# Moving two prompt-head steps of a decoding pass from the value phase into the key phase

### What is the reference?

```python
def mla_prompt(...):   # per block of 128 queries
    sc = (einsum(qa_b, c_kv) + einsum(qr_b, k_rope)) * MLA_SCALE
    p = softmax(where(kpos <= qpos, sc, NEG))
    return einsum('bhqk,bkc->bqhc', p, c_kv)

def fox_prompt(...):   # per block of 128 queries
    sc = einsum(q_b, k) * FOX_SCALE + cq_b[..., :, None] - cum[:, :, None, :]
    p = softmax(where(kpos <= qpos, sc, NEG))
    return einsum('bhqk,bkhd->bqhd', p, v)

def mla_sample(...):
    s_past = (einsum(q_abs, lat_past) + einsum(q_rope, kr_past)) * MLA_SCALE
    ...   # softmax over past and new, then the product with lat_past and c_kv

def fox_sample(...):
    s_past = einsum(q, k_past) * FOX_SCALE + cum_new[..., :, None] + suffix[..., None, :]
    ...   # softmax over past and new, then the product with v_past and v
```

### Which lines change?

`LOOP_UNITS` and `PK` set how many steps run before the latent phase: six in place of four. Steps 4 and 5 move from the value phase to the key phase on TensorE, VectorE and ScalarE, with steps 6 and 7 taking their places in the value phase. The rope-key rows and latent columns 0 and 1, which TensorE transposed between the scores of chunks 5 to 7, follow the scores of chunk 7. The last step's product stands behind value chunk 4 in place of the pass's end. The buffers of a step's weights and of their transposes are placed elsewhere, since three blocks of 128 columns are now needed.

```diff
--- before.py
+++ after.py
@@ -141,11 +141,10 @@
         return b * self.per[i % 2] + i // 2
 
 
-LOOP_UNITS = (["qr", "fqk", "cv", ("pt", 0), ("po", 0), ("pt", 1), ("po", 1), ("pt", 2), ("po", 2), ("pt", 3), ("po", 3), ("kr", 0)]
+LOOP_UNITS = (["qr", "fqk", "cv"] + [(u, m) for m in range(6) for u in ("pt", "po")] + [("kr", 0)]
               + [("lat", c) for c in range(4)] + [("kr", 1)] + [("lat", c) for c in range(4, 8)]
-              + [("pf", 0), ("pf", 1), ("pt", 4), ("po", 4), ("pt", 5), ("po", 5), ("pt", 6), ("pm", 0), ("pm", 1), "pn",
-                 ("po", 6), ("pt", 7), ("po", 7), "of", "om"])
-PK = 4
+              + [("pf", 0), ("pf", 1), ("pt", 6), ("po", 6), ("pt", 7), ("pm", 0), ("pm", 1), "pn", ("po", 7), "of", "om"])
+PK = 6
 
 
 def layer(nc, a, o, cst, where, h2_rows, slot_rows, y_rows, cst2, where2):
@@ -286,8 +285,8 @@
         qrTh = sb(P, plus(ZS, 512))
         cv = split(sb(PT * VH, plus(ZS, 640)), b=VH)
         qmat = split(PF[:, 0:512], b=32)
-        Pp = [ptF[:, 0:256], ptF[:, 256:512], kTs[:, 0, :], kTs[:, 1, :]]
-        ptp = [ptF[:, 512:768], ptF[:, 768:1024], kTs[:, 2, :], kTs[:, 3, :]]
+        Pp = [ptF[:, 0:384], ptF[:, 384:768], kTs[:, 0, :], kTs[:, 1, :]]
+        ptp = [ptM[:, 0:384], ptM[:, 384:768], kTs[:, 2, :], kTs[:, 3, :]]
         vnew, cnew = sb(512, plus(ZS, 896)), sb(128, plus(ZS, 1408))
         qd = lp(160)
         qa_b, qr_b = lp(HQ), lp(HQ)
@@ -803,7 +802,11 @@
                 pt_copy(1)
                 p_exp(3)
                 pt_copy(2)
+                p_exp(4)
                 pt_copy(3)
+                p_exp(5)
+                pt_copy(4)
+                pt_copy(5)
                 tb = take(("kr", 0))
                 act.activation(krTb[0], tb, ACT.Copy).then_inc(*took(("kr", 0)))
                 lat_copy(0)
@@ -812,13 +815,10 @@
                 lat_copy(4)
                 exps(KIND_F, PF)
                 lat_copy(6)
-                p_exp(4)
-                p_exp(5)
-                pt_copy(4)
                 p_exp(6)
-                exps(KIND_M, PM)
                 p_exp(7)
                 pt_copy(6)
+                exps(KIND_M, PM)
                 half_copy(("pm", 0), ptM[:, 0:512], "pv_done1")
             act.wait_ge(sem("p_exp"), 8 * NB)
             act.wait_ge(sem("p_o"), 8 * NB)
@@ -1328,15 +1328,21 @@
                 p_rows(2)
                 k_score(4)
                 p_pv(2)
+                p_score(4)
                 p_rows(3)
                 k_score(5)
                 p_pv(3)
+                p_score(5)
+                p_rows(4)
+                k_score(6)
+                p_pv(4)
+                p_rows(5)
+                k_score(7)
+                p_pv(5)
                 pe.wait_ge(sem("lat_in"), 32 * b + 32)
                 kr_rows(0)
-                k_score(6)
                 lat_cols(0)
                 lat_cols(1)
-                k_score(7)
                 pe.wait_ge(sem("suf"), b + 1)
                 for g in range(2):
                     for r in range(CJ):
@@ -1357,22 +1363,18 @@
                 lat_cols(7)
                 lat_score(3)
                 p_parts()
-                p_score(4)
-                p_score(5)
+                p_score(6)
+                p_score(7)
                 taken(("pf", 0))
                 taken(("pf", 1))
                 fox_pv(0)
                 max_rows(KIND_M)
-                p_rows(4)
+                p_rows(6)
                 fox_pv(1)
-                p_pv(4)
-                p_score(6)
-                p_rows(5)
+                p_pv(6)
                 max_cols(KIND_M)
                 fox_pv(2)
-                p_pv(5)
-                p_score(7)
-                p_rows(6)
+                p_rows(7)
                 fox_pv(3)
                 p_transposes(KIND_M, "pm", PM)
                 tb = give("pn")
@@ -1383,8 +1385,7 @@
                 tr(tb[0:NS, 0:HQ], PN[0:HQ, 0:NS])
                 given("pn", tr(tb[0:NS, HQ:2 * HQ], PN[0:HQ, NS:2 * NS]))
                 fox_pv(4)
-                p_pv(6)
-                p_rows(7)
+                p_pv(7)
                 fox_pv(5)
                 fox_pv(6)
                 taken("pn")
@@ -1399,7 +1400,6 @@
                     q = j % CJ
                     mm(O[HQ * q:HQ * q + HQ, P:2 * P], ptM[:, j * HQ:(j + 1) * HQ], lat[:, j, :], j < CJ, j >= NJ - CJ and q > 0)
                 mm(O[0:HQ, P:2 * P], pnT[0:NS, HQ:2 * HQ], cnew[0:NS, :], False, True).then_inc(sem("pv_done1"), 1)
-                p_pv(7)
                 pe.wait_ge(sem("osb"), 2 * b + 2)
                 tb = give("of")
                 given("of", tr(tb[:, 0:P], Osb[:, 0:P]))
@@ -1945,11 +1945,15 @@
                 p_largest(3)
                 k_blocks(5)
                 p_out(2)
+                p_largest(4)
                 k_blocks(6)
                 dve.wait_ge(sem("suf_sum"), 7 * b + 7)
                 dve.transpose(lfT, suf.rearrange("p a b -> p (a b)")).then_inc(sem("suf"), 1)
                 p_out(3)
+                p_largest(5)
                 k_blocks(7)
+                p_out(4)
+                p_out(5)
                 dve.wait_ge(sem("fox_all"), b + 1)
                 dve.tensor_reduce(m2[:, 0:1], ps[:, 0:1024], AX.X, ALU.max).then_inc(sem("max0"), 1)
                 lat_copy(3)
@@ -1961,17 +1965,14 @@
                 for g in range(2):
                     tb = take(("pf", g))
                     dve.transpose(ptF[:, 512 * g:512 * g + 512], tb).then_inc(*took(("pf", g)))
-                p_largest(4)
+                p_largest(6)
                 dve.wait_ge(sem("mla_scored"), 4 * b + 4)
                 dve.tensor_reduce(m2[:, 1:2], ps[:, 1024:2048], AX.X, ALU.max).then_inc(sem("max1"), 1)
-                p_largest(5)
+                p_largest(7)
                 max_all(KIND_M)
-                p_out(4)
-                p_largest(6)
-                pt_copy(5)
+                p_out(6)
                 bias(KIND_M)
-                p_out(5)
-                p_largest(7)
+                pt_copy(7)
                 tb = take(("pm", 1))
                 dve.wait_ge(sem("pv_done1"), b)
                 cp(ptM[:, 512:1024], tb).then_inc(*took(("pm", 1)))
@@ -1980,12 +1981,10 @@
                 dve.wait_ge(sem("sum_ps"), b + 1)
                 then(dve.reciprocal(rin, split(bank(7)[:, 360:364], b=2)[:, :, 0:1].rearrange("p a b -> p (a b)")))
                 dve.sem_inc(sem("pn_free"), 1)
-                p_out(6)
-                pt_copy(7)
+                p_out(7)
                 dve.wait_ge(sem("pv_done1"), b + 1)
                 ts(Osb[:, 0:P], bank(6)[:, 0:P], rin[:, 0:1], None, ALU.mult).then_inc(sem("osb"), 1)
                 ts(Osb[:, P:2 * P], bank(6)[:, P:2 * P], rin[:, 1:2], None, ALU.mult).then_inc(sem("osb"), 1)
-                p_out(7)
                 tb = take("of")
                 of = split(tb[:, 0:160], b=40)
                 then(cp(mixTs[0:64, :, bass.ds(b * NS, NS)], of[0:64, :, 0:NS]))
```

### What did one profiled run look like?

The page is one execution under the profiler, slowest core; times in us unless marked ns, Lnnn a source line. Parts: engine busy times, 40 slices in busy tenths (PEclk is TensorE's granted clock), DMA queues, the critical chain, the costliest instruction groups (busy, mean ns, idle before and its releaser), DMA issues. The chain is left out here.

```text
span 1288.1 us, 29391 instructions
## 1 busy us (share of the span) xinstructions
PE 1110.3 (86%) x12769; PEld 769.0 (60%) x12769; DVE 553.9 (43%) x1205; ACT 258.8 (20%) x618; POOL 245.2 (19%) x296
## 2 busy tenths in 40 slices
PE   2899998898978888998888889997699999999980
PEld 0444445666565656666575666455588888777750
DVE  1321046638465554748465564334322222222227
ACT  2120003222312222121312222223011111111112
POOL 3000011223141322324141321000112121111110
PEclk9999988796989789697979779997599999999995
DMA  9854543768485867849585877801699999999915
GB/s 331 321 216 170 162 151 133 276 244 322 163 331 197 316 259 266 344 160 366 181 340 200 309 277 265 271 1 69 215 328 346 317 333 327 324 327 331 332 41 206
DMA packets 129774, 324.23 MB, mean 252 GB/s; under 512 B 21221, under 2 KB 88741, under 8 KB 109058
## 3 DMA queue, kind: packets, MB, share of 16 engines
q0 software_dynamic: 28416, 165.18, 34.3%
q1 hardware_dynamic: 93346, 127.77, 29.6%
q10 hardware_dynamic: 7904, 29.73, 6.3%
HBM read 319.24 MB, written 19.65 MB: 263 GB/s over the span
## 5 line engine op out<-in xcount | busy, mean ns | idle before, releaser
L939 PE MATMUL ps<-region 128*32 128x128 f32 (+9 forms) x11572 | 955.7, 369 | 114.6 <-DVE region L1865 38.2
L939 PEld LDWEIGHTS ps<-region 128*32 128x32 f32 (+2 forms) x11572 | 639.6, 129 | 395.6 <-issue 275.0
L942 PE MATMUL ps<-region 128*128 128x128 f32 (+6 forms) x1197 | 188.6, 288 | 29.5 <-ACT region L654 12.1
L942 PEld LDWEIGHTS ps<-region 128*128 128x128 f32 (+6 forms) x1197 | 138.9, 149 | 88.0 <-issue 73.3
L1865 DVE STREAM_TRANSPOSE region<-region 128x1024 f32<-128x1024 f32 x124 | 146.5, 1221 | 6.5 <-DVE region L1921 5.2
L532 POOL DMA_INDIRECT region<-in_cache_fox_v_dram,region x64 | 59.9, 937 | 285.2 <-PE ps L939 197.1
L532 POOL DMA_INDIRECT region<-in_cache_fox_k_dram,region x64 | 60.2, 941 | 250.0 <-PEq L1008 135.7
L2168 DVE COPY region<-ps 128x768 f32<-128x768 f32 x32 | 30.6, 957 | 169.8 <-PE ps L942 169.8
L595 POOL DMA_INDIRECT y_rows<-region x32 | 29.9, 936 | 248.3 <-ACT region L896 185.9
L770 ACT ACTIVATE region<-ps,region 128x128 f32<-128x128 f32 (+3 forms) x64 | 33.7, 527 | 215.0 <-DVE region L1903 139.6
L2177 DVE COPY region<-ps 32x256 f32<-32x256 f32 x96 | 41.0, 427 | 65.4 <-PE ps L939 64.6
(11 more groups left out here) (260 smaller groups left out, 532.8 us busy)
## 6 DMA issues: line engine op xcount, KB each, us to landing
region<-in_w_gate_dram SPq DMA_DIRECT2D x32, 1024.0 KB, 10.8
region<-in_w_up_dram SPq DMA_DIRECT2D x32, 1024.0 KB, 15.8
region<-in_w_down_dram ACTq DMA_DIRECT2D x28, 1024.0 KB, 12.5
region<-in_w_ada_dram SPq DMA_DIRECT2D x12, 2048.0 KB, 13.7
region<-in_w_in_dram SPq DMA_DIRECT2D x3, 2048.0 KB, 8.0
region<-in_x_prompt_dram SPq DMA_DIRECT2D x2, 2048.0 KB, 11.0
region<-in_w_o_dram SPq DMA_DIRECT2D x4, 1024.0 KB, 7.4
region<-in_w_down_dram SPq DMA_DIRECT2D x4, 1024.0 KB, 12.5
```

Source lines behind the costliest of these rows:

```text
L939: return pe.matmul(out, l, r, start=start, stop=stop, skip_group_check=True)
L942: return pe.transpose(out, in_, ident[0:in_.shape[0], 0:in_.shape[0]])
```

### How fast was the old version?

| | us |
|---|---|
| time, median of 3 runs (lowest, highest) | 1291.57 (1287.74, 1292.14) |
| time of the profiled execution | 1290.05 |
| its span | 1288.1 |
| TensorE matmul busy in the span | 1110.3 (86%) |
| VectorE busy | 553.9 (43%) |
| ScalarE busy | 258.8 (20%) |
| one pass, from the transpose of the FoX weights (L1963) to the next one | 336.45 to 409.30 |

### What did the forecast say?

TensorE was taken to set the pass, with the value phase then ending by DMA. Per pass 3.8 - 3.2 - 0.5 = 0.1 us, 1 us over eight passes, so no real change: 1290 us, between 1275 and 1303 us.

### Did it help?

Run time went up by 2.9%.

| | before | after |
|---|---|---|
| median, us (lowest, highest) | 1291.86 (1287.74, 1296.26) | 1327.17 (1325.32, 1330.58) |
| time of the profiled execution | 1290.05 | 1327.3 |
| its span | 1288.1 | 1325.5 |
| TensorE matmul busy | 1110.3 | 1130.4 |
| VectorE busy | 553.9 | 547.9 |

The change made the kernel slower: ratio 1.0287, interval 1.0257 to 1.0318, and the medians lie 35.3 us apart. (The kernel before was measured again with it; its own median there is 1291.86 us.)

A forecast was written before the change was run, and what follows sets the result against it.

The forecast's parts named there:

- the second term: Value phase: 4.9 us of TensorE work leave, but the phase then ends by DMA, so only 3.2 us a pass come back.
- that phase then ends by DMA, and I give back only 3.2 us: Value phase: with steps 4 and 5 gone it ends by value transfers, giving back 3.2 us of 4.9 us.
- the four gathers: Value phase: gathers before the last value product, freed one by one by the first four products, need about 11 to 12 us.
- 4.9 us of TensorE work: Steps 4 and 5: three 384-column products, six 64-column products and six transposes, moved from value phase to key phase.
- The key phase 3.8 us longer: End of key phase: 3.8 us later, from work exceeding the waits, delayed transposes, and latent columns and rope-key rows after scores.
- My first theory: Key phase, stated for an experiment: moved 4.9 us cost more at granted clock about 0.5; cutting them gives 1275 to 1295 us.
- The turn of the pass 0.5 us shorter: Pass's end: last prompt step no longer stands ahead of the outputs, so TensorE's 0.52 us wait goes, saving 0.5 us.
- The waits for transposes: Late key phase: TensorE waits 1.46 and 1.27 us for VectorE's transposes before scores of chunks 6 and 7; steps 4 and 5 enter there.
- The strongest way to a slower end: Value phase: transfers gain only 2 us, giving 1301 us; nearly as likely as the faster way, chance of slower 0.28.

### Why was the prediction wrong?

The forecast was no change, 1290 us with a range of 1275 to 1303, and the kernel took 1327.17 us. Its sum, for each pass, was 3.8 us lost in the key phase, 3.2 won in the value phase and 0.5 at the turn of the pass. (That is 0.1 us lost a pass, which added to the 1291.57 us before gives 1292 and not 1290 us; the outcome doesn't hang on it.) The main cause of the measured outcome is the second term: **the value phase gives nothing back, because it now ends by the transfers of its last four chunks, first by waiting for them and then by TensorE's half clock behind the wait.** With these four transfers at half their bytes, and the instructions of TensorE, VectorE and ScalarE unchanged, the changed kernel took 1291.83 us, 35 us less than with all bytes, while the kernel before went only from 1293.48 to 1289.88 us.

Point by point:

- *The step that failed: "that phase then ends by DMA, and I give back only 3.2 us".* That the phase would end by DMA was right, the size wasn't: the value phase went from 25.39 to 25.26 us, 0.13 us in place of 3.2. Over the first seven passes the product of the last chunk started only 1.42 us earlier in the phase than before, and from there to the scaling of the outputs it took 1.29 us longer.
  - *The transfers were sized too short.* The forecast gave the four gathers 11 to 12 us. From the first issue to the product of the last chunk they took 14.5 to 16.4 us, with the DMA engines at 0.97 to 1.02 of their time in one pass. They also start later, 4.90 us into the phase in place of 4.27, as the longer scores of steps 6 and 7 now stand ahead of the first value product. So TensorE idled 2.42 us for value transfers in one pass, against 1.28 us in one pass before, and over all eight passes these waits grew from 3.7 us to 23.1 us.
  - *The clock behind the waits was left out.* The granted clock was 0.67 in the 5.2 us behind them in one pass, and the last 106 matmul records took 5.2 to 6.4 us in six of the eight passes and 3.65 us in the other two; before, this end of the phase never ran slow. 19.4 us more of waiting and 10.6 us of slow products (excesses of 1.55 to 2.72 us in these six) make most of the 32 us (35.3 less 3.6) that halving the transfers removed beyond its effect on the kernel before. Extra useless products inside the waits made the changed kernel 8 us faster, although they cost the kernel before 16 us; this shows that an idle TensorE there costs more than the idle time.
  - *Less work left the phase than was counted.* The forecast took 4.9 us of TensorE work out of it, but the change also moves the last step's product in, from behind the first scaling of the outputs. That is about 1.0 us (the last row of the phase had 114 records in 4.68 us before and has 106 in 3.65 us at full clock after). With the transfers halved in both kernels the value phases lie 4.0 us apart, so this was nearly all that the move of the steps could give.
- The Trainium skill has this pattern on the page "TensorE: Matmul & The Clock Gate", in the section "HAM oscillation — how this bites in real kernels": a wait for DMA lets the clock gate close, and the matmuls behind it run at half rate. The trace agrees in six of the eight passes, with 0.67 behind waits of 0.88 and 1.54 us in one of them; in the other two, waits of 0.55 and 1.60 us and of 1.11 and 1.52 us left the clock at 1.00.
- *The key phase 3.8 us longer.* Mis-sized: 5.09 us. The reasons given were TensorE work that doesn't fit into the waits, latent columns moved out of a wait to behind the last scores, and transposes pushed back. TensorE indeed has no break for 17 us of that phase in one pass, at a granted clock of 0.50 for most of them. The forecast took the durations of a pass whose key phase had about 10 us at half clock; the other passes of the kernel before had 15 to 25 us, so the chosen pass was no typical one. (Time at half clock is the sum, over windows of 1 us, of twice what the granted clock lacks to 1.) My first theory was that the moved work is dear because the clock is low there. With two thirds of the moved work cut out the key phase was still 36.12 us and the kernel at 1329.37 us, so taking that work out buys nothing; but the time at half clock rose in that run from 21.7 to 26.0 us a pass, worth about 2 us by the rate of half clock, and idle time by 0.65 us. Between the two kernels themselves the half clock of this phase rose from 18.7 to 21.7 us a pass, worth at most 1.5 of the 5.09 us, while idle time fell from 5.28 to 4.73 us. By these figures some 4 us are left for the moved work, as an estimate. Why the clock stays low for so long there, and whether another order of the steps would shorten the phase, stays open. With the transfers halved in both kernels the key phases differ by 3.97 us, close to the forecast, and the value phase pays it back in full.
- *The turn of the pass 0.5 us shorter, because a TensorE wait of 0.52 us goes.* Shorter it is, by 0.84 us, from 4.49 to 3.65, but not for that reason: TensorE still waits there, 0.70 us for the scaled outputs in one pass. What left the turn is the last step's product, about 1.0 us, which now lies in the value phase.
- *The waits for transposes, 1.46 and 1.27 us, would be filled.* Held: neither is left in the late key phase of the passes read.
- *The strongest way to a slower end, value transfers that gain only 2 us, 1301 us.* Its direction was the right one. It stopped short because the transfers let the last product start only 1.42 us earlier, the half clock behind took 1.29 us of that, and the key phase lost 5.09 us and not 3.8.

### What carries over to other kernels?

Work taken out of a phase pays only down to that phase's next bound. Here the four last chunks, whose slots the first products free one at a time, took 14.5 to 16.4 us from the first issue to the product of the last one, and removing TensorE's work beside them turned computation into waiting. Find that bound first, and price a new TensorE wait at more than its length: look at the granted clock in the window behind it, and compare the busy time of the same instructions before and after. Take durations from several passes, as one pass may have run with less time at half clock than the others.

### What did the runs show of the hardware that wasn't expected?

- Useless products can pay: five of them a pass, which cost the kernel before 16 us (1308.91 against 1293.01), took the changed kernel from 1327.17 to 1319.45 us.
- The clock stayed low under unbroken work: in 460 to 475 us of the trace after, the matmuls are busy for 5.00 of 5.00 us in each window and the granted clock is 0.50. The page "TensorE: Matmul & The Clock Gate" of the Trainium skill says, under "What's actually happening", that activity releases the throttle. By these rows unbroken work left it at 0.50 here for 15 us; the measurement decides. Why the clock stayed low was not tried.
- Cutting work can go with more time at half clock: with steps 4 and 5 cut to one block of keys, the changed kernel's key phase had 26.0 us at half clock a pass against 21.7, and kept its length. In the kernel before, where these steps lie in another phase, the same cut went with 22.0 us against 18.7.
- The same number of matmul records, 12769, was busy for 1110.3 us before and 1130.4 us after. Of the 37.4 us that the span grew by, more than half is thus slower work and not waiting.
